# Ordering a one-core kernel's instructions by counted steps instead of by modelled engine times, and splitting the heads' norms into stages

## The chip, the cores and the metric

One Trainium2 chip, one of its cores. The metric is the device time of one execution in microseconds (us); the kernel before takes 3246.79 us as the median of 3 runs (3243.81 to 3249.26). The engines run their own instruction queues, each in program order: PE (TensorE; matmuls and, beside them, weight loads), ACT (ScalarE), DVE (VectorE), POOL (GpSimd) and SP, which here issues the plain loads. They meet through semaphores.

## What is computed

Two blocks over 512 tokens of width 1024, in float32. The first has a gated delta-rule layer and a stick-breaking attention layer, the second windowed attention and mLSTM side by side, then a gather of experts.

```python
# layer 1, end: per head (8 heads of 128), then the output product
o = _rms(o, o_gain) * silu(z);   y = o @ w_out
# layer 2, stick-breaking, 16 heads of 64, q and k normed per head
logits = q @ k.T * Dh ** -0.5
log_keep = where(s < t, log_sigmoid(-logits), 0)
after = sum(log_keep) - cumsum(log_keep)
o = where(s < t, exp(log_sigmoid(logits) + after), 0) @ v;  y = (o * silu(z)) @ w_out
# block 2, mLSTM, 8 heads, in chunks with a running state C, n, m
num = (q k^T * w_intra) v + w_inter * (C q);  den = ...
h = num / maximum(|den|, exp(-m));  hm = rmsnorm(h) * sigmoid(mo)
mixed = sigmoid(gate_a) * (att @ w_a) + sigmoid(gate_m) * (hm @ w_m);  x += mixed @ w_out
# then: x += experts(...), 16 rows of 1024 for each of 8 heads and each token
```

## The kernel before

All products with weights go through `linear` (L287): output tiles of 128 columns, each of 8 **k steps** (K tiles of 128), and each k step is three matmuls of 128x128 by 512 (high and low halves of the float32 operands, `products`); the eight tiles of the attention's branch (`mix_att`) take one plain float32 matmul per k step, which the trace shows as two. A weight tile is loaded by SP into one of two `raw` slots, split by ACT (`weight_split`) and POOL, and used up to two tiles later.

Everything that is not such a product (heads, norms, recurrences) is mixed into this stream by a planner on the host, `work_order` (L243), which writes one list of items. Every engine's program walks this list and emits its own part of each item, so the list fixes the order in every queue. Work beside the stream is written as Python generators: `tick` (L182) lets each running generator go on once, in the order in which they were started; `linear` calls it before every k step (or every `pace[0]` k steps); `alone` and `drain` call it without a k step.

What decides when a generator goes on is, before, a model of durations: `STEPS` (L109) gives each kind of item engine times, `add` and `takes` (L148, L155) book them on four engine clocks, and `when` and `job` (L159, L174) yield until the item's inputs would be ready by PE's clock, a k step being 0.705 us. Each step takes the time at which the one before it would end as `ready=t`.

The stages that the change touches, in order of time:
- **z and the recurrence** (L392 to L407): eight tiles of z, with the delta rule's four state steps for two halves of the heads, and eight loads and dots of modulation rows, beside them.
- **heads' norms** (L409): for each of the 8 heads `delta_norm_a` (ACT square, PE sum) and `delta_norm_b` (ACT `Ln` and `Exp`, DVE scale and gate, ACT copy to `x_high`, DVE difference to `x_low`). Then `out_a`: its first tile waits for `x_high` and `x_low` of each head in turn.
- **keys and values** (L437, L448): 16 tiles with `head_square`, `head_norm` and `turn`.
- **stick-breaking** (L462): 16 heads on two lanes, even heads on PSUM banks 0 to 2, odd ones on 3 to 5, beside eight tiles of q (one bank, 7) and eight of z (`sb_z`: ACT `Silu`, with a table load before and after). A head is `logits` (PE), `scale` (DVE), `abs` (ACT, two), `ln` (ACT), `keep` (DVE), `sums` (PE), `after` (DVE), `weights` (ACT), `values` (PE), `out` (DVE). `logits` wants all three banks of its lane, the first of which the `out` of the head before frees. Both lanes' generators run in every tick, the even one first.
- **out_b** (L502), with `square` and `square_sum` for the next norm (L310).
- **mLSTM** (L575, L580): `columns`, then 8 heads on two lanes: `decay`, `qk`, `inter`, `kw`, `floor`, four `state` steps, `den`, `inverse`, `square`, `norm`, beside 8 tiles of `ga`, 8 of `mix_att`, 8 of `gm`. Then `mix_ml` and `out_2`.

In the list before, the linear stretches of the stick-breaking stage end before the last four heads: after `logits` 12 and 13 and one k step no k step is left. In the mLSTM stage heads 0 and 1 go together, with one k step between their state steps, heads 2 to 6 one after another (23 k steps from `decay` 4 to `decay` 5), and head 7's states have no k step beside them.

The constants and rules of the model:

```python
    HOP, SLACK, LINEAR = 0.2, 0.05, 0.705
    def when(self, kind, ready):
        ...
            if start <= self.now() + early:
                return
            yield start - early
```

Of the kernel before, what the change touches and what calls it, by code (L numbers as in the profile page):

```python
# [16 lines left out]
D = 1024  # L17
# [85 lines left out]
class Order:  # L103
# [88 lines left out]

    def until(self, time):
        self.free["PE"] = max(self.free["PE"], time)

    def alone(self):
# [3 lines left out]
        if len(self.items) == before:  # L200
            self.until(soon if soon < math.inf else self.now() + 0.5)
# [41 lines left out]
def work_order():  # L243
# [74 lines left out]
    def squares_done(at):  # L318
        while ("square_sum", at, KT - 1) not in seen:
            o.alone()  # L320
# [68 lines left out]
    o.drain()  # L389
    o.add("settle", "delta")  # L390

    def recurrence(half):  # L392
        t = o.now()
        for j in range(TB):
            if j:
                yield from o.when("state_in", t)
                t = o.add("state_in", j, half, o.bank(0, 4), ready=t)
            yield from o.when("state_out", t)
            out = o.bank(0, 4)
            t = o.add("state_out", j, half, out, o.bank(0, 4) if j < TB - 1 else None, ready=t)  # L400
        seen.add(("recurred", half))

    o.add("late_silu")
    o.background(recurrence(0), recurrence(1), modulation(56, 64, True))
    linear(D, "h1", lambda i, bank: o.add("delta_z", i, bank, ready=o.now()))
    while ("recurred", 0) not in seen or ("recurred", 1) not in seen:
        o.alone()  # L407

    def gated_norm(h):  # L409
        t = o.now()  # L410
        yield from o.when("delta_norm_a", t)
        b = o.bank(0, 8)
        t = o.add("delta_norm_a", h, b, ready=t)
        yield from o.job("delta_norm_b", h, b, ready=t)
        seen.add(("o", h))

    o.add("exp_and_ln")
    o.background(*(gated_norm(h) for h in range(H)))
# [2225 lines left out]
```

## Time and profile before

| | us |
|---|---|
| median of 3 runs | 3246.79 |
| the profiled execution: time / span | 3247.91 / 3246.0 |
| PE busy | 2694.1 (83%) |
| DVE / ACT / POOL busy | 1642.7 / 986.5 / 1465.9 |
| granted TensorE clock, mean | 0.940 |
| window 490 to 618: z, recurrence, heads' norms | 128 |
| window 786 to 1072: stick-breaking | 286 |
| window 1437 to 1740: mLSTM | 303 |
| window 1900 to 3246: experts | 1346 |

The profile page gives one execution. A busy PE is one with a matmul in flight; how fast it goes is the granted clock, 1.0 for 2.4 GHz and 0.5 for 1.2 GHz. The last 1346 us are the experts' gathers, at 399 GB/s with the DMA engines busy all the time; the change doesn't touch them. Windows and timeline rows count us from the span's start; "[0.79 <-DVE s_o L2049]" is the engine's idle time before the row and what ended it.

### The profile page before, as it was taken

What the parts mean: (1) busy time and instruction counts of PE and PEld (TensorE: products, weight loads), DVE (VectorE), ACT (ScalarE), POOL (GpSimd) and SP (SyncE); (2) the same over time, 40 slices, a digit from 0 to 9 for tenths busy, and PEclk for the clock granted to TensorE, in tenths of its full rate; (3) what the DMA queues carried; (4) which work ended last, traced back from release to release, by engine and by line L of the source; (5) the groups of instructions that cost most, each with busy time, mean ns of one, the idle gap of its engine ahead of it and who ended that gap; (6) DMA issues with size and microseconds to landing.
All of it is one profiled execution on the core that took longest, in us unless ns stands there. A gap on an engine that the chain in (4) does not pass through costs nothing.

```text
span 3246.0 us, 27499 instructions
## 1 busy us (share of the span) xinstructions
PE 2694.1 (83%) x9628; PEld 1577.2 (49%) x9628; DVE 1642.7 (51%) x3060; ACT 986.5 (30%) x1796; POOL 1465.9 (45%) x1256
## 2 busy tenths in 40 slices
PE   4798889699997889999998867777777777777778
PEld 2576677366564667766466642223222222222223
DVE  4777543222333245322223388785884488444442
ACT  3544322344455244543142312111111111111111
POOL 1454222133110232220022357777777777777774
PEclk8899899799999899987998989999999999999999
DMA  5433003122110121120121269999999999999997
GB/s 200 133 117 117 20 1 109 41 72 72 33 39 13 56 65 59 54 65 20 39 71 53 78 241 409 409 409 405 409 401 409 409 409 394 409 409 410 409 409 311
DMA packets 183767, 664.54 MB, mean 205 GB/s; under 512 B 20176, under 2 KB 21584, under 8 KB 183504
## 3 DMA queue, kind: packets, MB, share of 16 engines
q0 software_dynamic: 147456, 536.94, 41.6%
q1 hardware_dynamic: 36176, 125.84, 12.1%
q8 instruction: 80, 1.31, 0.2%
q14 instruction: 55, 0.45, 0.0%
HBM read 660.60 MB, written 2.10 MB: 204 GB/s over the span
## 4 chain that ended last, share of the span: by engine, by line
PE 44%; DMA 23%; DVE 14%; POOL 10%; issue 5%; ACT 4%; SPq 0%; ACTq 0%; DVEq 0%; POOLq 0%
PE two_banks L953 22%; PE three_banks L953 21%; DMA late_rows<-in_down,p_misc 6%; DMA late_rows<-in_up,p_misc 6%; POOL late_rows L2443 5%; POOL early_rows L2443 5%; DMA early_rows<-in_up,p_misc 5%; DMA early_rows<-in_down,p_misc 2%; DMA raw<-in_w_ada_T 2%; DVE late_rows L2371 2%; DVE raw L1801 1%; DVE early_rows L2371 1%; DVE p_scr L1779 1%; DMA raw<-in_w_tiles 1%; PE three_banks L957 1%
## 5 line engine op out<-in xcount | busy, mean ns | idle before, releaser
L2411 POOL TENSOR_TENSOR w_low<-raw,w_high 128x1024 fp32r<-128x1024 f32 (+1 forms) x156 | 376.6, 2415 | 1259.0 <-ACT w_high L1343 1253.7
L953 PE MATMUL three_banks<-late_rows,p_misc 128*128 128x512 f32 x1088 | 536.3, 620 | 160.8 <-DMA late_rows<-in_up,p_misc 123.3
L953 PE MATMUL three_banks<-early_rows,p_misc 128*128 128x512 f32 x960 | 470.8, 618 | 150.7 <-DMA early_rows<-in_up,p_misc 105.0
L953 PE MATMUL two_banks<-x_high,w_high 128*128 128x512 f32 x1168 | 519.2, 444 | 40.2 <-ACT s_q L1343 10.6
L953 PE MATMUL two_banks<-x_high,w_low 128*128 128x512 f32 x1168 | 476.1, 408 | 0.0
L953 PE MATMUL two_banks<-x_low,w_high 128*128 128x512 f32 x1168 | 475.9, 407 | 0.0
L2371 DVE CUSTOM_DVE_ANT_0 late_rows<-late_rows,two_banks 128x1024 f32<-128x1024 f32 x272 | 329.4, 1218 | 221.9 <-DMA late_rows<-in_down,p_misc 221.9
L953 PEld LDWEIGHTS three_banks<-late_rows,p_misc 128*128 128x128 f32 x1088 | 189.4, 191 | 498.9 <-DMA late_rows<-in_up,p_misc 312.5
L2371 DVE CUSTOM_DVE_ANT_0 early_rows<-early_rows,two_banks 128x1024 f32<-128x1024 f32 x240 | 290.7, 1217 | 195.3 <-DMA early_rows<-in_down,p_misc 185.8
L953 PEld LDWEIGHTS three_banks<-early_rows,p_misc 128*128 128x128 f32 x960 | 167.0, 191 | 439.6 <-DMA early_rows<-in_up,p_misc 272.7
L1343 ACT ACTIVATE p_misc<-const,p_misc 128x128 f32<-128x128 f32 x512 | 190.3, 398 | 617.4 <-PE three_banks L953 589.2
L2443 POOL DMA_INDIRECT late_rows<-in_up,p_misc x272 | 265.3, 975 | 85.5 <-issue 57.0
L2443 POOL DMA_INDIRECT late_rows<-in_down,p_misc x272 | 256.2, 942 | 102.8 <-issue 61.1
L953 PEld LDWEIGHTS two_banks<-x_high,w_high 128*128 128x128 f32 x1168 | 228.2, 195 | 132.9 <-issue 72.5
L2443 POOL DMA_INDIRECT early_rows<-in_up,p_misc x240 | 233.6, 973 | 75.0 <-issue 51.8
L2443 POOL DMA_INDIRECT early_rows<-in_down,p_misc x240 | 228.6, 952 | 79.7 <-issue 52.9
L953 PEld LDWEIGHTS two_banks<-x_low,w_high 128*128 128x128 f32 x1168 | 229.6, 197 | 61.7 <-issue 16.3
L953 PEld LDWEIGHTS two_banks<-x_high,w_low 128*128 128x128 f32 x1168 | 228.1, 195 | 56.4
L1343 ACT ACTIVATE w_high<-raw 128x1024 fp32r<-128x1024 f32 (+1 forms) x156 | 162.1, 1040 | 98.3 <-DMA raw<-in_w_tiles 56.6
L2421 POOL TENSOR_TENSOR g_ltm<-g_lt,const 128x512 f32<-128x512 f32 x48 | 68.4, 1438 | 130.2 <-DVE small L1949 68.3
L953 PE MATMUL three_banks<-s_flat,const 128*128 128x128 f32 (+3 forms) x304 | 84.0, 430 | 14.9 <-DVE s_flat L1787 13.3
L1343 ACT ACTIVATE p_misc<-p_misc 128x16 f32<-128x16 f32 (+2 forms) x39 | 8.7, 224 | 263.4 <-DVE p_misc L2371 188.4
(331 smaller groups left out, 3252.4 us busy)
## 6 DMA issues: line engine op xcount, KB each, us to landing
raw<-in_w_tiles SPq DMA_DIRECT2D x162, 512.0 KB, 3.5
raw<-in_w_ada_T SPq DMA_DIRECT2D x48, 512.0 KB, 3.6
late_rows<-in_down,p_misc POOLq DMA_INDIRECT x272, 13.9
late_rows<-in_up,p_misc POOLq DMA_INDIRECT x272, 14.3
early_rows<-in_down,p_misc POOLq DMA_INDIRECT x240, 13.7
early_rows<-in_up,p_misc POOLq DMA_INDIRECT x240, 14.0
xT<-in_xT SPq DMA_DIRECT2D x1, 2048.0 KB, 11.0
g_q<-in_w_ada_T SPq DMA_DIRECT2D x1, 2048.0 KB, 16.2
```

The source lines that it names most:

```text
L953: return e.matmul(o, l, r, start=start, stop=stop)
L957: return e.transpose(o, i, ident[part, part])
L1343: return e.activation(o, i, func, **k)
L1779: return e.tensor_tensor(o, a, b, op)
L1801: return e.tensor_tensor_reduce(row, row, c, 1.0, 0.0, ALU.mult, ALU.add, o)
L2371: e.tensor_tensor_reduce(row, row, two_banks, 1.0, 0.0, ALU.mult, ALU.add, chosen[j % 2]["dots"][:, m:m + 1]).then_inc(*dve.done(("down", ...
L2411: e.tensor_tensor(low, raw_tile(slot, n), high.bitcast(F32), ALU.subtract).then_inc(*pool.done(("weights", m), ("raw_free", slot, use)))
L2421: e.tensor_tensor(v3(ltm), v3(lt), per_block(cst("levels", level)), ALU.mult).then_inc(*pool.done(("ltm", h, level)))
L2443: e.indirect_dma_start(row_slot(slot), None, A[name], bass.IndirectOffsetOnAxis(ap=chosen[j % 2]["idx"].bitcast(U32)[:, m:m + 1], axis=0)) ...
```

## The change

The planner gets a second clock, `self.clock`, that counts k steps: a linear item adds its k steps, some kinds of items add a fixed number from a new table `WORK`, `alone` adds 1 when nothing was added. `until_clock` yields until that clock has reached a number.

- `linear` ticks after each `pace[0]` k steps and once more after the tile's `after`, where it ticked before each; the number of ticks per tile is the same, but the one at a tile's border now comes ahead of the next tile's `weight_split` and load.
- z and `out_a` run with `pace` 4, `out_b`, mLSTM and the products after it with 2. The recurrence is one generator that adds one half's state step per tick.
- The heads' norms: all eight `delta_norm_a` first, then `delta_norm_b` of head h followed by the new `delta_norm_c` of head h-1; the copy to `x_high` and the difference to `x_low` move from b to c.
- `head_square` follows its tile by 3 counted steps, `turn` and `square_sum` by one tick.
- Stick-breaking and mLSTM heads wait by counted steps after their last PE item instead of by modelled times. Delta-rule chunks, attention and the sigmoids stay with the model.

```diff
@@ -131,8 +131,12 @@
+    WORK = {"stick_logits": 3, "stick_sums": 7.5, "stick_values": 3, "head_square": 1.5, "turn": 1.7,
+            "ml_decay": 1.6, "ml_qk": 1.3, "ml_inter": 1.6, "ml_kw": 1.7, "ml_floor": 1.6, "ml_state": 2,
+            "ml_square": 1.3}
-        self.items, self.running = [], []
+        self.items, self.running, self.clock = [], [], 0
@@ -148,6 +152,7 @@
+        self.clock += where[2] - where[1] if kind == "linear" else self.WORK.get(kind, 0)
@@ -190,6 +195,11 @@
+    def until_clock(self, clock):
+        while self.clock < clock:
+            yield
@@ -198,6 +208,7 @@
+            self.clock += 1
@@ -288,12 +299,16 @@
         for i in range(n // P):
             m = weights()
             bank = o.bank(lo, hi)
-            for k in range(0, KT, pace[0]):
+            at = 0
+            for k in range(pace[0], KT, pace[0]):
+                o.add("linear", m, at, k, x, i == 0, bank, landed[m])
                 o.tick()
-                o.add("linear", m, k, k + pace[0], x, i == 0, bank, landed[m])
+                at = k
+            o.add("linear", m, at, KT, x, i == 0, bank, landed[m])
             if tiles[m][3]:
                 busy[landed[m][0]] = False
             after(i, bank)
+            o.tick()
     def modulation(first, end, late):
         for tile in range(first, end):
@@ -308,16 +323,17 @@
     def squares(at, i, bank):
-        ended = o.add("square", at, i, ready=o.now() + 1)
+        o.add("square", at, i)
         def add():
-            yield from o.job("square_sum", at, i, bank, ready=ended)
+            yield
+            o.add("square_sum", at, i, bank)
             seen.add(("square_sum", at, i))
         o.background(add())
     def squares_done(at):
         while ("square_sum", at, KT - 1) not in seen:
-            o.alone()
+            o.tick()
@@ -387,37 +403,36 @@
         for name in "qkv":
             linear(P, "h1", lambda i, bank: o.background(silu(name, h, o.add("conv", name, h, bank, ready=o.now()))))
+    pace[0] = 4
     o.add("settle", "delta")
...
+    def recurrence():
         for j in range(TB):
...
+            for half in range(2):
+                if j:
+                    o.add("state_in", j, half, o.bank(0, 4))
+                yield
+            for half in range(2):
+                out = o.bank(0, 4)
+                o.add("state_out", j, half, out, o.bank(0, 4) if j < TB - 1 else None)
+                yield
+        seen.add("recurred")
     o.add("late_silu")
...
+    o.background(recurrence(), modulation(56, 64, True))
+    linear(D, "h1", lambda i, bank: o.add("delta_z", i, bank))
+    while "recurred" not in seen:
+        o.tick()
     o.add("exp_and_ln")
...
+    norm_banks = [o.bank(0, 8) for _ in range(H)]
+    for h in range(H):
+        o.add("delta_norm_a", h, norm_banks[h])
+    for h in range(H + 1):
+        if h < H:
+            o.add("delta_norm_b", h, norm_banks[h])
+        if h:
+            o.add("delta_norm_c", h - 1)
@@ -435,23 +451,28 @@
     o.add("norm_kv", squares1)
     def normed(what, lo, hi):
...
+        def post(i):
+            yield from o.until_clock(o.clock + 3)
             b = o.bank(lo, hi)
...
+            o.add("head_square", what, i, b)
+            yield
+            o.add("head_norm", what, i, b)
+            yield from o.until_clock(o.clock + 4)
+            seen.add((what, i))
         def evac(i, bank):
...
+            o.add("head_copy", what, i, bank)
+            o.background(post(i))
...
@@ -460,39 +481,49 @@
     def stick_breaking(h, lane):
...
+        while ("sb_q", h // 2) not in seen:
         own = lambda: [o.that_bank(3 * lane + i) for i in range(3)]
...
         a = own()
...
+        o.add("stick_logits", h, lane, a)
+        sent = o.clock
+        o.add("stick_scale", h, lane, a)
+        yield from o.until_clock(sent + 2)
+        o.add("stick_abs", h, lane)
+        yield from o.until_clock(sent + 6)
+        o.add("stick_ln", h, lane)
+        yield from o.until_clock(sent + 8)
+        o.add("stick_keep", h, lane)
+        yield from o.until_clock(sent + 11)
         b = own()
...
+        o.add("stick_sums", h, lane, b)
+        sent = o.clock
+        yield
+        o.add("stick_after", h, lane, b)
+        yield from o.until_clock(sent + 2)
+        o.add("stick_weights", h, lane)
+        yield from o.until_clock(sent + 5)
         c = o.that_bank(3 * lane)
...
+        o.add("stick_values", h, lane, c)
+        sent = o.clock
+        yield
+        o.add("stick_out", h, lane, c)
+        seen.add(("stick", h))
+        yield from o.until_clock(sent + 2)
     linear(D, "hq", normed("sb_q", 6, 7), 7, 8)
...
+    def sb_gate(i):
+        while ("stick", 2 * i) not in seen or ("stick", 2 * i + 1) not in seen:
...
+        o.add("sb_gate", i)
     def sb_z(i, bank):
...
+        o.add("sb_z", i, bank)
+        o.background(sb_gate(i))
+    while ("sb_q", KT - 1) not in seen:
     linear(D, "hq", sb_z)
@@ -500,11 +531,14 @@
     squares2 = o.that_bank(4)
     def sb_out(i, bank):
-        o.add("add_gated", 2, i, bank, ready=o.now())
+        o.add("add_gated", 2, i, bank)
         squares(2, i, squares2)
+    pace[0] = 2
     linear(D, "o2", sb_out)
+    pace[0] = 4
     o.add("settle", "layer3")
+    pace[0] = 1
@@ -568,46 +611,56 @@
     linear(D, "h3", sigmoid_of("mo"))
     o.add("settle", "mlstm")
+    pace[0] = 2
     o.add("ml_gates", weights(), *gate_banks)
...
+    o.add("ml_rows", *gate_banks)
     def columns():
...
+        yield from o.until_clock(o.clock + 14)
+        o.add("ml_columns", o.bank(4, 6), o.bank(4, 6))
         o.add("settle", "mlstm2")
+        seen.add("columns")
     def mlstm(h, lane):
...
+        while "columns" not in seen:
         mine = lambda: o.bank(3 * lane, 3 * lane + 3)
...
+        o.add("ml_decay", h, lane, mine())
+        yield from o.until_clock(o.clock + 2)
+        o.add("ml_qk", h, lane, mine())
+        yield
         o.add("ml_inter", h, lane, mine())
+        yield
         o.add("ml_kw", h, lane, mine())
...
+        yield
+        o.add("ml_floor", h, lane, mine())
+        yield from o.until_clock(o.clock + 2)
         num, den = o.that_bank(3 * lane + 1), o.that_bank(3 * lane + 2)
         for j in range(TB):
...
+            last = j == TB - 1
+            o.add("ml_state", h, lane, j, num, den, None if last else o.that_bank(3 * lane))
+            if not last:
+                yield from o.until_clock(o.clock + 1)
+        o.add("ml_den", h, lane, den)
+        sent = o.clock
+        yield
+        o.add("ml_inverse", h, lane)
+        yield from o.until_clock(sent + 7)
         b = o.that_bank(3 * lane)
...
+        o.add("ml_square", h, lane, num, b)
+        yield
+        o.add("ml_norm", h, lane, b)
+        yield
...
@@ -1511,6 +1564,8 @@
                     *act.done(("bank", *bank)))
                 previous()
                 f(g_dec[:, h], g_dec[:, h], ACT.Exp, scale=-0.5).then_inc(*act.done(("o_rstd", h)))
+            def delta_norm_c(h):
                 e.wait_ge(*at["o_gated", h])
                 f(x_high[:, h], g_o[:, h], ACT.Copy).then_inc(*act.done(("x_high", "o1", h)))
@@ -1984,6 +2039,8 @@
                 e.wait_ge(*at["z", h])
                 previous()
                 tt(g_o[:, h], g_o[:, h], g_z[:, h], ALU.mult).then_inc(*dve.done(("o_gated", h)))
+            def delta_norm_c(h):
                 split_x("o1", h, g_o[:, h])
             def add_gated(s, i, bank):
```

The lines that this takes the place of in the heads of the stages stand in the code above; `token_major` changes in the same manner, with one tick in place of the modelled wait.

## Rows read from the trace of the kernel before

**Rows 1.** The page, its part 2: the granted clock in 40 slices

```profile
PEclk8899899799999899987998989999999999999999
```

**Rows 2.** Windows: busy us (instructions) by engine, then granted clock, DMA share, GB/s

```profile
core 0: us, PE busy (x) PEld busy (x) DVE busy (x) ACT busy (x) POOL busy (x), PEclk, DMA share, GB/s
490.00:566.00 76.00, 70.22 (x400) 60.67 (x400) 23.93 (x33) 20.55 (x28) 17.13 (x8) 0.98 0.33 111
566.00:618.00 52.00, 20.86 (x34) 8.10 (x35) 17.09 (x24) 20.99 (x34) 1.84 (x1) 0.54 0.07 20
786.00:1072.00 286.00, 249.65 (x927) 160.72 (x928) 95.88 (x83) 144.70 (x146) 37.96 (x16) 0.93 0.09 30
1371.00:1417.00 46.00, 46.00 (x198) 34.82 (x197) 5.54 (x8) 27.13 (x41) 14.88 (x8) 1.00 0.28 82
1437.00:1740.00 303.00, 282.34 (x948) 171.16 (x948) 85.24 (x133) 95.09 (x149) 37.68 (x16) 0.82 0.13 42
```

**Rows 3.** Timeline of one head's norm: start, us, engine, line, tiles, idle before

```profile
566.32 0.63 ACT L1343 ACTIVATE g_dec<-g_q 128x512 f32<-128x512 f32 x1
567.09 2.04 PE L953 MATMUL three_banks<-g_dec,const 128*128 128x512 f32 x2 [2.77 <-ACT g_dec L1343]
569.17 0.69 ACT L1343 ACTIVATE g_dec<-three_banks,const 128x512 f32<-128x512 f32 x1 [2.23 <-PE three_banks L953]
569.89 0.63 ACT L1343 ACTIVATE g_dec<-g_dec 128x512 f32<-128x512 f32 x1
570.55 0.75 DVE L1787 SCALAR_TENSOR_TENSOR g_q<-g_q,param,g_dec 128x512 f32<-128x512 f32 x1 [10.98 <-ACT g_dec L1343]
571.41 0.69 DVE L1779 TENSOR_TENSOR g_q<-g_q,g_z 128x512 f32<-128x512 f32 x1
572.13 0.63 ACT L1343 ACTIVATE x_high<-g_q 128x512 fp32r<-128x512 f32 x1 [1.61 <-DVE g_q L1779]
572.79 0.69 DVE L1779 TENSOR_TENSOR x_low<-g_q,x_high 128x512 fp32r<-128x512 f32 x1 [0.69 <-ACT x_high L1343]
```

**Rows 4.** Tile g_z: the gates of all heads' norms, first and last start

```profile
L1779 DVE TENSOR_TENSOR g_q<-g_q,g_z x8: 692/693/693, 571.4 to 615.8; 128x512 f32<-128x512 f32 x8
```

**Rows 5.** Windows of the stick-breaking stage, columns as in rows 2

```profile
901.00:1005.00 104.00, 103.81 (x410) 68.67 (x411) 37.10 (x32) 64.59 (x59) 18.98 (x8) 0.98 0.13 41
1005.00:1072.00 67.00, 44.24 (x142) 24.73 (x141) 23.70 (x22) 26.85 (x27) 0.00 (x0) 0.85 0.00 0
```

**Rows 6.** Timeline of PE in that stage: logits 12 and 13, sums, logits 15

```profile
1005.34 4.03 PE L953 MATMUL three_banks<-s_q,s_k 64*128 64x512 f32 x16
...
1020.16 10.92 PE L953 MATMUL three_banks<-s_flat,const 128*128 128x512 f32 x36 [9.90 <-DVE s_flat L1787]
...
1039.66 2.42 PE L953 MATMUL three_banks<-s_q,s_k 64*128 64x512 f32 x8 [0.79 <-DVE s_o L2049]
```

**Rows 7.** Timeline of DVE there: two scales, and the out of head 13

```profile
1007.80 3.10 DVE L1787 SCALAR_TENSOR_TENSOR s_flat<-three_banks,s_mask 128x1280 f32<-128x1280 f32 x2 [2.55 <-PE three_banks L953]
...
1038.91 0.69 DVE L2049 COPY s_o<-three_banks 64x512 f32<-64x512 f32 x1 [0.81 <-PE three_banks L953]
```

**Rows 8.** Timeline of ACT there: a z tile's end, abs of two heads, ln of two

```profile
1010.30 0.60 ACT L1343 ACTIVATE s_z<-two_banks 128x512 f32<-128x512 f32 x1 [7.84 <-PE two_banks L953]
1010.92 1.28 ACT L1346 ACT_TABLE_LOAD   x1
1012.21 5.03 ACT L1343 ACTIVATE s_flat<-s_flat 128x1280 f32<-128x1280 f32 x4
1017.15 2.60 ACT L1343 ACTIVATE s_flat<-s_flat,const 128x1280 f32<-128x1280 f32 x2
```

**Rows 9.** Windows of the mLSTM stage: heads 0 and 1, head 4, head 7

```profile
1437.00:1488.00 51.00, 49.53 (x144) 30.39 (x144) 12.88 (x23) 12.45 (x20) 7.45 (x4) 0.56 0.10 31
...
1575.00:1608.00 33.00, 32.95 (x107) 16.06 (x105) 9.32 (x16) 5.03 (x8) 0.00 (x0) 1.00 0.13 43
...
1713.00:1740.00 27.00, 15.81 (x44) 10.00 (x44) 6.08 (x11) 8.76 (x16) 0.00 (x0) 0.51 0.00 0
```

**Rows 10.** Timeline of PE, inside head 4: eight k steps of the attention's branch

```profile
1595.77 7.13 PE L953 MATMUL two_banks<-a_out,raw 128*128 128x512 f32 x16
```

More of the change, by code:

```diff
@@ L389, in work_order @@
     o.drain()
+    pace[0] = 4
     o.add("settle", "delta")
-    def recurrence(half):
-        t = o.now()
+    def recurrence():
         for j in range(TB):
[L395 to L401, printed above, removed]
-    o.add("late_silu")
[L404 to L415, printed above, removed]
-    o.add("exp_and_ln")
-    o.background(*(gated_norm(h) for h in range(H)))
-    while not all(("o", h) in seen for h in range(H)):
-        o.alone()
+            for half in range(2):
[7 more added lines that the diff above has]
+        seen.add("recurred")
+    o.add("late_silu")
+    o.background(recurrence(), modulation(56, 64, True))
+    linear(D, "h1", lambda i, bank: o.add("delta_z", i, bank))
+    while "recurred" not in seen:
+        o.tick()
+    o.add("exp_and_ln")
+    norm_banks = [o.bank(0, 8) for _ in range(H)]
[6 more added lines that the diff above has]
+            o.add("delta_norm_c", h - 1)
     squares1 = o.that_bank(4)
@@ L482, in stick_breaking @@
-        ends["stick", h] = yield from o.job("stick_out", h, lane, c, ready=t)
+        o.add("stick_logits", h, lane, a)
[8 more added lines that the diff above has]
+        yield from o.until_clock(sent + 11)
+        b = own()
+        o.add("stick_sums", h, lane, b)
@@ L485, in work_order @@
     linear(D, "hq", normed("sb_q", 6, 7), 7, 8)
-    def sb_gate(i, t):
-        while ("stick", 2 * i) not in ends or ("stick", 2 * i + 1) not in ends:
+    def sb_gate(i):
+        while ("stick", 2 * i) not in seen or ("stick", 2 * i + 1) not in seen:
             yield
-        yield from o.job("sb_gate", i, ready=max(t, ends["stick", 2 * i], ends["stick", 2 * i + 1]))
+        o.add("sb_gate", i)
     def sb_z(i, bank):
-        o.background(sb_gate(i, o.add("sb_z", i, bank, ready=o.now())))
@@ L527, in evac, with token_major, post @@
             o.background(post(i, o.add("head_copy", what, i, bank, ready=o.now())))
+        return evac
+    def token_major(what):
+        def post(i, t):
+            yield from o.when("turn", t)
+            o.add("turn", what, i, o.bank(4, 6), ready=t)
+        def evac(i, bank):
+            o.background(post(i, o.add("turn_copy", what, i, bank, ready=o.now())))
         return evac
@@ L570, in work_order @@
     o.add("settle", "mlstm")
+    pace[0] = 2
     gate_banks = o.that_bank(4), o.that_bank(5)
     o.add("ml_gates", weights(), *gate_banks)
-    rows = o.add("ml_rows", *gate_banks, ready=o.now())
+    o.add("ml_rows", *gate_banks)
     def columns():
-        yield from o.when("ml_columns", rows)
-        ends["columns"] = o.add("ml_columns", o.bank(4, 6), o.bank(4, 6), ready=rows)
+        yield from o.until_clock(o.clock + 14)
+        o.add("ml_columns", o.bank(4, 6), o.bank(4, 6))
         o.add("settle", "mlstm2")
+        seen.add("columns")
@@ L597, in mlstm @@
-        t = yield from o.job("ml_den", h, lane, den, ready=t)
-        t = yield from o.job("ml_inverse", h, lane, ready=t)
-        yield from o.when("ml_square", t)
+            last = j == TB - 1
[7 more added lines that the diff above has]
+        yield from o.until_clock(sent + 7)
@@ L600, in mlstm @@
         b = o.that_bank(3 * lane)
-        t = o.add("ml_square", h, lane, num, b, ready=t)
-        ends["ml", h] = yield from o.job("ml_norm", h, lane, b, ready=t)
+        o.add("ml_square", h, lane, num, b)
+        yield
+        o.add("ml_norm", h, lane, b)
+        yield
     o.background(columns(), *(in_turn(mlstm, range(n, H, 2), n) for n in range(2)))
     linear(D, "h3", sigmoid_of("ga"))
-    linear(D, "att", lambda i, bank: o.add("mix_att", i, bank, ready=o.now()))
+    linear(D, "att", lambda i, bank: o.add("mix_att", i, bank))
```

44 lines of the change are left out of this document (8 added, 36 removed).

## Prediction

> **What bounds the kernel now.** I read the granted clock over the span first, then windows cut at the stages' ends, then the timeline inside the stages that the change reorders. The experts' 1346 us are bound by gathers and only start earlier or later. Before them the kernel is bound by PE, in three ways that cost differently. In the linear stretches PE is dense at the upper clock: 198 matmuls in 46.00 us, so a k step of three takes 0.70 us [rows 2]. In the heads' norms (566 to 618) PE has 20.86 us of work in 52 and everything waits for one chain per head. In stick-breaking PE is idle for 286 - 249.65 = 36.35 us, and in mLSTM only for 303 - 282.34 = 20.66 us, but there the granted clock is 0.82 [rows 2], while the page shows 0.9 in most slices before the experts [rows 1]. Of the clock each row gives the granted share alone; 0.5 is 1.2 GHz, 1.0 is 2.4 GHz.
>
> All estimates below are made against the profiled execution, 3247.91 us, which is 1.12 above the median.
>
> **Heads' norms: -25.** Before, one head runs ACT square, PE sum, ACT Ln and Exp, DVE scale and gate, ACT copy, DVE difference, and ACT takes the next head's square only after the copy. The gates start at 571.4 and 615.8 for the first and last of 8, so a head costs 44.4 / 7 = 6.34 us [rows 4], and the first square to the last difference is some 51.5 us. After, ACT has eight squares of about 0.55, then per head Ln 0.72 (569.17 to 569.89), Exp 0.66, copy 0.55: 1.93 us. DVE has scale 0.86 (570.55 to 571.41), gate 0.72, difference 0.70: 2.28 us, the larger. The copy of head h-1 stands behind the Exp of head h and its gate was done a head earlier, so it doesn't wait; PE's sums, 2.04 each and partly overlapped, go ahead of the Ln they feed [rows 3]. First square to last difference becomes 4.5 + 1.4 + 8 x 2.28 + 0.7 = 25 us, a gain of 26.5. PE then starts `out_a`'s other tiles after thin work, and some five k steps at the lower clock, 0.6 more each, are no longer hidden: +2. I take -25, bounds -28 and -21. Next late is DVE.
>
> **z and the recurrence: -3.** PE is idle 76 - 70.22 = 5.8 us there [rows 2]. With four k steps between state steps no state step waits; but the last one comes after z's last tile, so its 1 us and its copy lie ahead of the squares. Bounds -6 and +2. The eight loads and dots of modulation rows need two ticks each and there are 17; one that slips lies beside `out_a`.
>
> **Stick-breaking: +18.** The overhead before, in three parts: 36.35 idle in all, of which 22.8 in 1005 to 1072 and 0.2 in 901 to 1005 [rows 5], leaving 13.4 before 901. In the tail the clock of 0.85 costs up to another 10 of the 67 us. Together about 48. The counted order removes the tail: I follow its rules through one pair of heads. The even head's `logits` are sent at clock S, the odd ones' in the same tick at S + 3. One k step per tick follows: `abs` at S+4 and S+5, `ln` at S+6, even `keep` at S+8, odd `ln` at S+9; at S+11 even `sums`, odd `keep` and odd `sums` (to S+26). A k step later even `after`, `weights`, `values` and odd `after`, `weights`; a k step later even `out`, odd `values`; a k step later the next pair's. So a pair takes 38 counts with 27 of its own and 11 k steps, a little fewer while `head_square` counts too; eight pairs fit in the 128, and z's last k steps run after the last head. No tail.
>
> But two waits come up in every pair. First: in the tick that starts a pair, the even lane adds `logits`, `scale`, and only then the odd lane its previous `out`, `logits`. DVE so has the even `scale` ahead of the `out` that frees the odd lane's bank. A scale starts 2.46 us after its logits start (1005.34 to 1007.80) and takes 1.55 (half of 3.10), PE goes on 0.75 after the out's start (1038.91 to 1039.66) [rows 6, 7]; odd logits start 4.7 us after the even ones, which are 2.0 long (half of 4.03): 2.7 us idle. Second: odd scale then ends at 8.7, and ACT, in order, does even abs (2.5), odd abs from 8.7 to 11.3, then even ln (1.3), half of each row of rows 8; DVE's keep ends at 14.2. PE is through odd logits and eight k steps at 6.75 + 5.6 = 12.4, so `sums` waits 1.9. Third, a z tile's end puts 0.60 + 1.28 us [rows 8] and a weight split into ACT's queue: by where it falls in the pair 0 to 4.8 us of delay, about 2 a pair over the positions. With 1 for the clock after such gaps: 2.7 + 1.9 + 2 + 1 = 7.6 a pair, 8 pairs less the first pair's 2.7 = 58. Then 4 where the planner waits for the last q without k steps, and 4 after z's last tile (Silu, table load, first copies). 66 against 48: +18. Bounds: 0 if half of the waits are hidden, +35 if ACT's queue delays twice as much.
>
> **mLSTM: -30.** Work at the upper clock: a k step of the attention's branch takes 7.13 / 8 less the overlap of its matmuls, 0.87 [rows 10]; head 4's 33 us at clock 1.00 [rows 9] hold 23 of them, 20 us, so a head costs 13. From 1437 on: 8 x 13 + 112 k steps x 0.70 + 64 x 0.87 = 238, against 303: 65 of overhead, of which 20.66 idle and the rest clock (0.18 x 303 = 55 at most). The counted order: both heads of a pair in every tick, two k steps after each tick; decay, qk, inter, kw, floor, four states, then three ticks to `square` and two more: 26 k steps a pair, 104 for four pairs. From k step 16 that ends at 120 of 192, so head 7's tail (27 us with 15.81 busy at clock 0.51 [rows 9]) goes. Idle left: `square` behind den, inverse and a sigmoid on ACT, 2 to 3 us in two pairs; 5 for the last gate's sigmoid and the first copies; 1 at columns: 11. The clock: heads 0 and 1 before run their states with one k step between two of them, and PE is busy 49.53 of 51 us at 0.56, where head 4 with two k steps after one state keeps 1.00 [rows 9]. After, there are two k steps after two states, between these. I take a lost clock of 24 us (6 a pair): 238 + 11 + 24 = 273, -30. Bounds: -54 if none is lost, 0 if as much is lost as now.
>
> At this place the Trainium skill has a rule on reading such a row: "Trainium Kernel Development and Optimization", Performance Expectations, calls matmul busy time a bad metric for the distance to the roofline, as matmuls are pipelined. By busy time mLSTM could give back its 20.66 idle us at most, and the sum would be 20 higher. The trace agrees with the rule here: 49.53 of 51 busy at 0.56.
>
> **The rest: +6.** `square_sum` in `out_b` and `out_2` now follows its tile by two k steps, 1.4 us, and its chain (DVE 0.75, ACT 0.63 [rows 3], semaphores) takes 1.7: 0.3 in each of 16 tiles, +5; `turn` one k step after its copy, +1. The tick at a tile's border, moved ahead of `weight_split`, changes the ACT, POOL and SP order of every stage by one split that is wanted two tiles later: 0, with 5 either way for the delta-rule stage, whose modelled times shift.
>
> Sum: -25 - 3 + 18 - 30 + 6 = -34. 3247.91 - 34 = 3213.9; on the scale of the median **3213**.
>
> **The rivals.**
> 1. The clock in the pairs doesn't recover and only the idle time goes, -10 instead of -30: 3233. For it: 0.56 with paired heads.
> 2. No loss in stick-breaking (the waits lie under ACT work that PE would wait for anyway, bound 0) and little lost clock (-50): 3175. For it: the whole tail of 22.8 idle us goes.
> 3. Slower: PE stays at the lower clock through all four paired sections. Each is 26 us of heads and 24 k steps, 43 us. Heads 0 and 1 took 51 us where 26 + 9 k steps are 32, a factor 1.55; 43 becomes 67, four times 24 is 96 in place of the 24 taken: 3213 + 72 = 3285. It decides from 24 + 34 = 58 us of lost clock, 14.5 a pair. Against it: every tick brings two k steps.
>  The clock-gate page, "TensorE: Matmul & The Clock Gate", Part 1, says that the default is throttled and activity releases it. By that rule paired sections that keep PE active would be released; the row of heads 0 and 1, busy and at 0.56, shows that busy alone isn't it.
> 4. The norms stay serial, because some wait in b still ends with the copy: 3238. The diff leaves b no such wait.
>
> **How the numbers follow.** Forecast 0.50 (own range 3195 to 3230), rival 1 0.18, rival 2 0.16, rival 3 0.12, rival 4 0.04. Two tenths of a per cent, about what a measurement of this kernel can tell from no change, are 6.5 us. Faster: 0.50 + 0.13 + 0.16 + 0.02 = 0.81; within 0.09 (the ends of rivals 1, 3 and 4); slower 0.10. The range 3175 to 3260 leaves out half of rival 2 and most of rival 3.
>
> **What would show it.** Norm gates 2.3 us apart instead of 6.34. In stick-breaking, idle PE ahead of each odd `logits`, ended by DVE's `out`, of 2.7 us, and no stretch without k steps at the end; if the stage is shorter than 286, the pair's waits were wrong. In mLSTM four equal sections, mean clock about 0.9; the forecast falls if it stays near 0.6 there. Anything over 5 us in attention, kv or before 490 would be a step that I don't have.

## The result, and the profile after

The changed kernel takes **3174.87 us** (median of 4 runs, 3172.17 to 3182.48) against 3245.44 before: a ratio of 0.978, 95% interval 0.977 to 0.980, 70.6 us less. The forecast was 3213, 34 less, in a range of 3175 to 3260. The profiled execution took 3173.57 us, with a span of 3171.8 against 3246.0.

The products of three matmuls a k step, from the delta rule's q, k and v to `out_2`, come in the same order and number in both kernels: 1168 k steps in 146 tiles, numbered from 0, all of them in both traces (`mix_att`, the gates and the experts' queries aren't counted). So the first matmul of tile n is the same work in both, and cutting at those starts gives stages of equal content, which windows at fixed times don't. Starts in us from the span's start, profiled executions:

| from | before | after | difference | forecast |
|---|---|---|---|---|
| start to the last matmuls of the last delta-rule chunk | 488.5 | 500.0 | +11.5 | 0 |
| to tile 40: z, recurrence, heads' norms, `out_a` | 183.2 | 147.4 | -35.8 | -28 |
| 40 to 56: keys and values | 106.3 | 111.3 | +5.0 | +1 |
| 56 to 72: q, z, stick-breaking | 293.7 | 275.7 | **-18.0** | **+18** |
| 72 to 80: `out_b` | 59.6 | 60.8 | +1.2 | +2.5 |
| 80 to 112: attention, six tiles of mo | 269.5 | 268.1 | -1.4 | 0 |
| 112 to 136: two tiles of mo, mLSTM and its branches, six of `mix_ml` | 374.8 | 335.5 | **-39.3** | **-30** |
| 136 to 144: two tiles of `mix_ml`, six of `out_2` | 51.7 | 53.4 | +1.7 | +2.5 |
| 144 to the end: two tiles of `out_2`, experts | 1418.7 | 1419.6 | +0.9 | 0 |

The sum is -74.2, the difference of the spans. The page's clock row answers to [rows 1]; the three slices at 8 in front are the delta rule's, the fourth, from 1824 us on, the first of the experts', and all between them, mLSTM's too (7 and 8 before), are at 9:

```profile
PEclk8989989999999999999999989999999999999999
```

The same three stages as windows cut at the tiles, columns as in [rows 2]. First the kernel before:

```profile
488.50:671.70 183.20, 140.44 (x636) 105.45 (x634) 49.63 (x71) 56.91 (x81) 38.12 (x16) 0.85 0.23 75
778.00:1071.70 293.70, 256.26 (x944) 164.15 (x944) 103.46 (x95) 148.85 (x152) 37.96 (x16) 0.93 0.09 29
1400.80:1775.60 374.80, 351.87 (x1241) 222.05 (x1240) 105.35 (x170) 120.37 (x181) 59.16 (x25) 0.85 0.15 47
```

and the kernel after:

```profile
500.00:647.40 147.40, 132.66 (x635) 104.84 (x635) 49.08 (x71) 56.17 (x81) 38.48 (x16) 0.96 0.30 93
758.70:1034.40 275.70, 255.66 (x944) 162.45 (x944) 102.31 (x95) 148.60 (x146) 37.92 (x16) 0.97 0.10 31
1363.30:1698.80 335.50, 314.13 (x1242) 201.49 (x1241) 98.98 (x170) 119.90 (x181) 58.27 (x25) 0.96 0.17 52
```

Read busy and idle apart. In the norms' stage idle PE falls from 42.8 to 14.7 us, and 7.8 us of busy time go with the clock (0.85 to 0.96). In stick-breaking it is idle time alone, 37.4 to 20.0. In mLSTM idle time hardly moves, 22.9 to 21.4; the same 1240 or so matmuls are busy for 37.7 us less, at a clock of 0.96 instead of 0.85. So the largest gain is one that no count of idle time shows.

The gates of the heads' norms, which answer to [rows 4], are 13.8 / 7 = 1.97 us apart instead of 6.34:

```profile
L1834 DVE TENSOR_TENSOR g_q<-g_q,g_z x8: 692/693/693, 577.6 to 591.4; 128x512 f32<-128x512 f32 x8
```

In stick-breaking the pairs don't look as predicted. Three in a row, as windows:

```profile
832.50:859.00 26.50, 25.22 (x96) 15.30 (x95) 10.89 (x9) 13.59 (x14) 2.36 (x1) 1.00 0.07 20
859.00:885.50 26.50, 25.22 (x96) 15.30 (x95) 10.89 (x9) 13.59 (x14) 2.36 (x1) 1.00 0.07 21
885.50:912.00 26.50, 25.22 (x96) 15.30 (x95) 10.89 (x9) 13.59 (x14) 2.36 (x1) 1.00 0.07 20
```

Their busy times are equal to the hundredth of a microsecond, with 1.28 us idle at full clock. PE in one of them (start, us, engine, line, tiles, idle before):

```profile
832.89 2.42 PE L1006 MATMUL three_banks<-s_q,s_k 64*128 64x512 f32 x8
...
839.14 2.42 PE L1006 MATMUL three_banks<-s_q,s_k 64*128 64x512 f32 x8
...
844.63 4.56 PE L1006 MATMUL three_banks<-s_flat,const 128*128 128x512 f32 x18 [0.78 <-DVE s_flat L1842]
...
857.71 1.10 PE L1006 MATMUL two_banks<-s_z,const 128*128 128x512 f32 x2 [0.50 <-ACT s_z L1396]
```

Even `logits` start at 832.89, odd ones at 839.14, 6.25 us later; between them lie the odd head's `values` and two k steps, and no wait. A pair takes 8 k steps, not 11. In the list the 1.5 counts of `head_square`, added in a tick between two of the lanes' steps, let the even lane go on one tick ahead of the odd one in the second pair, and so in each pair while there are q tiles. Only the first and the last pair have both `logits` in one tick; in the last, which has an `out` ahead, the predicted wait stands, 2.31 us for the 2.7 worked out:

```profile
966.66 2.42 PE L1006 MATMUL three_banks<-s_q,s_k 64*128 64x512 f32 x8
971.39 4.21 PE L1006 MATMUL three_banks<-s_q,s_k 64*128 64x512 f32 x6 [2.31 <-DVE s_o L2106]
```

### The profile page after: what moved, and what is told of

Its sections match the earlier page's. It is cut to its first block, busy times and chain, and to the rows that moved or that the text cites. A ratio compares the mean times of both kernels' runs of the same rounds, so it can differ in the third digit from the quotient of the medians.

```text
span 3171.8 us, 27499 instructions
## 1 busy us (share of the span) xinstructions
PE 2652.7 (84%) x9628; PEld 1550.1 (49%) x9628; DVE 1631.6 (51%) x3060; ACT 987.6 (31%) x1796; POOL 1461.5 (46%) x1256
## 4 chain that ended last, share of the span: by engine, by line
DMA 21%; PE 15%; POOL 8%; DVE 7%; issue 4%; ACT 1%; ACTq 0%; DVEq 0%; POOLq 0%
PE three_banks L1006 9%; PE two_banks L1006 6%; DMA early_rows<-in_up,p_misc 6%; DMA late_rows<-in_up,p_misc 6%; DMA late_rows<-in_down,p_misc 5%; POOL late_rows L2500 4%; DMA early_rows<-in_down,p_misc 4%; POOL early_rows L2500 4%; DVE late_rows L2428 2%; DVE early_rows L2428 1%; DVE p_scr L1834 1%; DVE p_misc L2394 0%; DVE p_misc L2337 0%; DMA raw<-in_w_tiles 0%; DVE p_misc L2343 0%
## 5 line engine op out<-in xcount | busy, mean ns | idle before, releaser
L1006 PE MATMUL two_banks<-x_high,w_high 128*128 128x512 f32 x1168 | 510.3, 437 | 48.9 <-DVE x_low L1834 14.7
L2500 POOL DMA_INDIRECT late_rows<-in_up,p_misc x272 | 265.5, 976 | 85.2 <-issue 59.1
L2478 POOL TENSOR_TENSOR g_ltm<-g_lt,const 128x512 f32<-128x512 f32 x48 | 66.9, 1410 | 107.4 <-PE three_banks L1006 60.8
## 6 DMA issues: line engine op xcount, KB each, us to landing
xT<-in_xT SPq DMA_DIRECT2D x1, 2048.0 KB, 10.9
```

The source lines that it names most:

```text
L1006: return e.matmul(o, l, r, start=start, stop=stop)
L2478: e.tensor_tensor(v3(ltm), v3(lt), per_block(cst("levels", level)), ALU.mult).then_inc(*pool.done(("ltm", h, level)))
L2500: e.indirect_dma_start(row_slot(slot), None, A[name], bass.IndirectOffsetOnAxis(ap=chosen[j % 2]["idx"].bitcast(U32)[:, m:m + 1], axis=0)) ...
```

## The experiments

**The locked lanes.** Was the order wrong, or the prices of its waits? One entry taken out of the table gives the order that the prediction derived:

```diff
-    WORK = {..., "stick_values": 3, "head_square": 1.5, "turn": 1.7,
+    WORK = {..., "stick_values": 3, "turn": 1.7,
```

> The changed kernel with one entry less in the table of counted work: head_square counts 0 instead of 1.5. The list of stick-breaking then has the order that the prediction derived: logits, scale of the even head, out, logits, scale of the odd head in one tick, in all pairs. In the changed kernel the two lanes run apart and a pair takes 26.5 us with 1.3 us of idle PE. From the first k step of tile 56 to that of tile 72 the changed kernel takes 275.7 us, before 293.7. Theory A: the prediction's two waits were right for that order and only the order was derived wrongly: PE idle 2.3 to 2.7 us ahead of each odd logits, ended by DVE's out, and 1.9 to 3.2 ahead of the even sums, in seven pairs: 30 to 41 us more, 306 to 317 for this stretch, and 3205 to 3216 in all. Rival B: the waits are hidden by work that PE would wait for anyway (the lower bound of the prediction): the stretch takes 270 to 284 and the time is 3170 to 3184.

Measured 3234.59 us (ratio to before 0.997, 0.996 to 0.998); tiles 56 to 72 take 329.9 us, 54.2 more than in the changed kernel and more than either theory said. The wait ahead of odd `logits` is there in all seven pairs behind the first and is 2.31 us in each. PE's `logits` of two pairs, the DVE rows between them, and windows of the stretch, of the third wait and of what follows it:

```profile
844.39 2.42 PE L1006 MATMUL three_banks<-s_q,s_k 64*128 64x512 f32 x8
849.12 3.00 PE L1006 MATMUL three_banks<-s_q,s_k 64*128 64x512 f32 x8 [2.31 <-DVE s_o L2106]
...
887.21 2.42 PE L1006 MATMUL three_banks<-s_q,s_k 64*128 64x512 f32 x8
891.94 4.63 PE L1006 MATMUL three_banks<-s_q,s_k 64*128 64x512 f32 x8 [2.31 <-DVE s_o L2106]
```

```profile
846.85 1.49 DVE L1842 SCALAR_TENSOR_TENSOR s_flat<-three_banks,s_mask 128x1280 f32<-128x1280 f32 x1 [5.74 <-PE three_banks L1006]
848.37 0.69 DVE L2106 COPY s_o<-three_banks 64x512 f32<-64x512 f32 x1
```

```profile
757.60:1087.50 329.90, 285.34 (x945) 179.55 (x945) 105.86 (x95) 146.95 (x146) 39.23 (x16) 0.87 0.08 26
...
889.70:892.00 2.30, 0.06 (x1) 0.06 (x1) 2.15 (x2) 0.81 (x1) 0.00 (x0) 0.95 0.00 0
892.00:900.00 8.00, 8.00 (x16) 5.25 (x17) 2.15 (x2) 3.57 (x4) 0.00 (x0) 0.50 0.00 0
```

The `out` (848.37) stands behind the even `scale` (846.85) on DVE, as predicted. What was sized wrongly is what comes after the wait: the same eight matmuls take 4.63 us instead of 2.42, and the granted clock is 0.50 (1.2 GHz) in the 8 us from 892. Of the 54.2 us, 24.5 are idle time (44.56 against 20.04) and 29.7 are busy time for the same work. Theory A holds for the place of this wait. Its other one, ahead of the even `sums`, comes in two pairs only (1.88 and 4.68 us); instead, PE waits twice for ACT's square of a q tile:

```profile
862.12 2.04 PE L1006 MATMUL two_banks<-s_z,const 128*128 128x512 f32 x2 [3.88 <-ACT s_z L1396]
...
939.67 2.04 PE L1006 MATMUL two_banks<-s_z,const 128*128 128x512 f32 x2 [3.80 <-ACT s_z L1396]
```

Of some 86 us at a granted clock of 0.50 in this stretch (17 in the changed kernel), 61 set in within 2 us of the end of one of the seven waits; the rest lies elsewhere, some of it behind these two. All in all the price is 1.3 to 1.8 times what theory A put on it.

**The lanes held apart.** The locked kernel with a rule that sets the distance:

```diff
+    sent_last = [-100]
...
+        yield from o.until_clock(sent_last[0] + 6)
         a = own()
         o.add("stick_logits", h, lane, a)
-        sent = o.clock
+        sent = sent_last[0] = o.clock
...
-        yield from o.until_clock(sent + 11)
+        yield from o.until_clock(sent + 12)
```

> The kernel of the locked lanes (head_square counts 0) with a rule of its own that holds the lanes apart: logits of either lane are not added before 6 counted steps after the last logits, and sums 12 instead of 11 steps after their logits. Theory A: only the distance of the lanes matters; no odd logits stands directly behind an even one, the idle 2.31 us ahead of each odd logits go, and with them the clock's loss behind them: the stretch from tile 56 to 72 goes from 329.9 back to 270 to 282, the time from 3234.6 to 3169 to 3181. Rival B: what helped was another effect of the 1.5 counts (fewer k steps per pair, more left for the end): the stretch stays over 300 and the time over 3200.

Measured 3183.55 us, 2.5 over the range; tiles 56 to 72 take 281.4, inside it, at a clock of 0.98:

```profile
758.60:1040.00 281.40, 256.31 (x945) 159.23 (x945) 106.33 (x95) 147.34 (x146) 39.17 (x16) 0.98 0.10 30
```

So 48.5 of the 54.2 us come back with the distance (and `sums` one count later); B falls. The rule's 6 counts are not as good as the order that came about by itself (275.7): the trace has waits of up to 3.3 us ahead of `sums`.

**One k step between thin steps.** In mLSTM, is it the spacing that lifts the clock?

```diff
     o.add("settle", "mlstm")
-    pace[0] = 2
```

> The changed kernel with one k step instead of two after each tick in the mLSTM stage (branch ga, mix_att and gm ahead of the product with hm): pairs of heads with one k step between two state steps, as heads 0 and 1 had before at a granted clock of 0.56. Order of the items and their number are otherwise the same; a pair spans some 18 k steps instead of 26. Theory A: the share of k steps between the thin steps sets the clock: the granted clock over the four pairs falls from 0.95 to 0.75 or lower and the stage gets 40 to 65 us longer (heads 0 and 1 before: 51 us for what takes 32 at the upper clock, 19 lost a pair): 3215 to 3240. Rival B: the low clock of heads 0 and 1 before came from the thin stretch just ahead of them, not from the spacing: the clock in the pairs stays at 0.90 or over and the time within 8 us of 3175.

Measured 3220.94 us (ratio 0.993, 0.991 to 0.995), inside the range of theory A. The four pairs of heads, in the changed kernel and, in the second fence, here:

```profile
1402.50:1606.00 203.50, 193.99 (x744) 112.74 (x745) 70.69 (x120) 59.72 (x97) 11.32 (x5) 0.95 0.11 34
```

```profile
1400.10:1600.00 199.90, 180.51 (x642) 106.63 (x641) 59.58 (x107) 55.22 (x90) 11.25 (x5) 0.79 0.05 17
```

The same heads take as long with 100 matmuls fewer beside them: the clock falls from 0.95 to 0.79, not quite to the 0.75 named, and idle time rises from 9.5 to 19.4 us. Rival B, that the clock stays at 0.90, falls. The spacing is the main cause; about a fifth of the 46 us is idle time. What starts the low clock this run doesn't separate from what keeps it: its three long stretches at 0.50 (24, 20 and 34 us) each set in within 7 us of a wait of 2.3 to 3.7 us. In the kernel before, heads 0 and 1 have such a stretch, 34 us from 1451 on, with no wait of even a microsecond in the 13 us ahead of it.

**The norms alone**, in the kernel before:

```diff
-    o.background(*(gated_norm(h) for h in range(H)))
...
+    for h in range(H):
+        o.add("delta_norm_a", h, norm_banks[h])
+    for h in range(H + 1):
+        if h < H:
+            o.add("delta_norm_b", h, norm_banks[h])
+        if h:
+            o.add("delta_norm_c", h - 1)
+    o.until(max(o.free.values()))
...
```

> The kernel before with the heads' norms alone changed: all eight squares and sums first, then Ln, Exp, scale and gate of head h ahead of the copy and the difference of head h-1. The list behind the norms has the order of the kernel before. Theory A (the prediction's): gates 2.0 to 2.3 us apart, and the gain of the norms holds by itself: 25 to 29 us, 3216 to 3220. Rival B: a part of it depends on the changed recurrence ahead of it, whose last state step leaves PE at the upper clock (granted 0.80 over the norms after, 0.56 before): 18 to 24 us, 3221 to 3227.

Measured 3212.41 us, 33.5 below before and below both ranges; in the profile the stage to tile 40 takes 154.3 us, 28.9 less than before. That is A's place, with more gain; 5 us of the rest lie between tiles 56 and 72, where the list is that of before, and have no explanation here. The other 6.9 us of -35.8 belong to z and the recurrence.

**The tick at a tile's border**, put back ahead of each k step up to the last delta-rule chunk:

```diff
             for k in range(pace[0], KT, pace[0]):
+                if first[0]:
+                    o.tick()
                 o.add("linear", m, at, k, x, i == 0, bank, landed[m])
-                o.tick()
+                if not first[0]:
+                    o.tick()
...
```

> The changed kernel with one part undone: up to the last delta-rule chunk the planner ticks ahead of each k step again, so that the tick at a tile's border comes behind the next tile's weight split and load; the rest of the list keeps the changed order. In the changed kernel z's first k step starts at 501.0, before at 494.0, so 7 us were lost ahead of z. Theory A: the order at the borders is the whole cause: z's first k step starts at 494 (plus or minus 2) and the time is some 7 below the changed kernel, 3168. Rival B: the 7 us come from something else than this order (a difference between executions): it stays at 499 to 503 and the time at 3172 to 3178.

Measured 3163.9 us (ratio 0.975, 0.973 to 0.976), 11 below the changed kernel. z's first k step starts at 485.9, 8 us earlier than A said; 4.6 of them are there because A's 494.0 forgot that the changed recurrence lets four of z's k steps go first. It holds beyond this run: that step starts at 498.7 to 505.0 in the six profiles with the changed recurrence and the new place of the tick, and at 485.9 to 491.6 in the four with the old place. A holds for the cause: up to the last chunk matmul PE is busy for nearly the same time in all three (before, changed, and this one, within 5 us), and its idle time is 98.8, 109.4 and 99.1 us:

```profile
0.00:488.50 488.50, 389.71 (x2147) 307.79 (x2148) 308.80 (x443) 197.51 (x311) 171.18 (x103) 0.90 0.30 98
```

```profile
0.00:500.00 500.00, 390.57 (x2147) 308.06 (x2148) 310.30 (x443) 197.50 (x311) 167.72 (x103) 0.90 0.29 95
```

```profile
0.00:485.00 485.00, 385.86 (x2148) 306.50 (x2149) 307.80 (x443) 197.48 (x311) 170.92 (x103) 0.90 0.30 98
```

The mechanism is in the lists. Before, the first chunk's first step comes after 78 k steps. With the tick ahead of the split the modelled times shift, it comes after 96, and there and after 144 the planner waits for heads with no k step left to give: between 154.3 and 176.8 and between 260.1 and 295.6 us no k step starts in the trace, where before the longest such stretch among these tiles is 10.9 us.

**Keys and values.** 

```diff
-            yield from o.until_clock(o.clock + 3)
+            yield from o.until_clock(o.clock + (4 if what == "sb_k" else 3))
...
         def post(i):
             yield
+            yield
             o.add("turn", what, i, o.bank(4, 6))
```

> The changed kernel with head_square of the keys 4 counted steps behind its tile instead of 3, and turn two ticks behind instead of one; the list from the q tiles on is unchanged. In the changed kernel tiles 40 to 56 (keys and values) take 111.3 us, before 106.3; ahead of each keys' sum PE waits for ACT, which has the copy (0.60), the next weight tile's split (1.05) and the square (0.62) in a row, 2.3 us, where three k steps are 2.1. Theory A: that is the whole of the 5 us: 105.5 to 107 for the stretch and 3167 to 3172 in all. Rival B: the sums cost more for another reason (their weights' load, their place among the k steps): 110 to 112, and the time of the changed kernel.

Tiles 40 to 56 take 106.4 us, in A's range; they take 106.3 or 106.4 in all four kernels with this place and 111.2 or 111.3 in the six profiles with the other. ACT and PE of one key tile in the changed kernel:

```profile
664.01 0.60 ACT L1396 ACTIVATE s_k<-two_banks 128x512 f32<-128x512 f32 x1 [2.15 <-PE two_banks L1006]
...
664.50 1.05 ACT L1396 ACTIVATE w_high<-raw 128x1024 fp32r<-128x1024 f32 x1
...
665.45 0.62 ACT L1396 ACTIVATE s_z<-s_k 128x512 f32<-128x512 f32 x1
...
666.18 0.30 PEld L1006 LDWEIGHTS three_banks<-s_z,const 128*128 128x128 f32 x2 [0.55 <-ACT s_z L1396]
```

The weight tile's split stands between copy and square, and PE's weight load for the sum waits 0.55 us. But this is only half of it: a key tile goes from 6.85 to 6.47 us, 2.6 us in eight, and a value tile, whose `turn` stood one k step behind its copy, from 6.33 to 6.05, 2.3 us in eight. The time is 3173.8 us, hardly below 3174.87; in this profile the stage from tile 112 to 136 took 4 us longer, as the next run shows.

**The changed kernel again.**

> The changed kernel itself, once more, beside the runs that are compared with it: 3172 to 3182 as before. What it tells: the mLSTM stretch from tile 112 to tile 120 took 102.3 us in the first execution of it and 107.3 in the two experiments whose order is the same there. If it takes 107 here, the first execution had 5 us of luck with the clock; if 102, the order ahead of it decides.

3176.55 us, and 102.3 for tiles 112 to 120 (two of mo, six of ga). With the same list in that stage, five profiles have 102.2 to 102.4 us and three 107.3 (the border tick, the locked lanes, the later keys). In all of them PE first waits 5.69 us ahead of the first `decay`, a wait that the change has brought, since DVE's copy of `columns` stands behind two gates of ga:

```profile
1404.35 0.69 DVE L1842 SCALAR_TENSOR_TENSOR m_ga<-two_banks,m_ga 128x512 f32<-128x512 f32 x1 [2.67 <-ACT m_ga L1396]
1404.96 0.28 DVE L2234 COPY small<-three_banks 128x32 f32<-128x32 f32 x2
1405.29 2.07 PE L1006 MATMUL three_banks<-rows,const 8*128 8x512 f32 x2 [5.69 <-DVE small L2234]
```

Only the clock after that differs, 0.87 or 0.81 over the 35.5 us that begin 39.2 behind the start of tile 112:

```profile
1402.50:1438.00 35.50, 32.71 (x144) 21.70 (x145) 11.84 (x22) 8.87 (x14) 6.55 (x3) 0.87 0.18 60
```

```profile
1398.30:1433.80 35.50, 32.71 (x134) 21.61 (x134) 11.45 (x21) 8.86 (x14) 6.56 (x3) 0.81 0.18 60
```

The first row is of the changed kernel, the second of the later keys. The Trainium skill ("TensorE: Matmul & The Clock Gate", Part 1) says that how many matmuls run slowly after a kernel's start differs from run to run. No run here shows this for one kernel: the two profiles of the changed kernel both have 102.3 us, and the 5 us lie between kernels whose lists differ only ahead of this stage. That the order ahead of it decides, as the expectation has it, is no more than possible on two profiles.

**All mends, three mends, and a later first pair.**

> All that was found put together: border ticks as before the change up to the last delta-rule chunk (11 us in the first experiment), head_square 4 steps behind all its tiles and turn two ticks behind (5 us in keys and values), square_sum four k steps behind its tile in out_b and out_2 (1.3 and 1.7 us), and lanes held apart by a rule (6 steps; sums 13 steps behind logits), which should take the 0.78 and 0.50 us of idle PE in each pair and the 2.31 and 3.19 us of the last and the first pair: 8 us or so. Expected 3146 to 3158. If it is not under 3160, the rule that holds the lanes apart costs what the waits cost.

3165.14 us: over the range. The rule that holds the lanes apart (here with `sums` 13 counts behind and q's squares one later) makes tiles 56 to 72 287.0 us instead of 275.7, and so takes back 11 us of what the other mends give. Without it, with the border tick, the later keys and `square_sum` two k steps later (one more `yield` where `pace[0]` is 2):

> The changed kernel, its own order of stick-breaking kept, with three places mended: border ticks as before the change up to the last delta-rule chunk (first experiment: z's first k step at 485.9 in place of 501.0), head_square 4 counted steps behind the keys' tiles and turn two ticks behind (106.4 us in place of 111.3 for tiles 40 to 56), square_sum four k steps behind its tile in out_b and out_2 (57.8 in place of 60.8 to 62.4 and 51.6 in place of 53.4 in the experiment with all mends). Sum: 11 + 5 + 3 + 2 = 21 us under the changed kernel: 3150 to 3159, the upper end where mLSTM takes its longer course of 107 us for tiles 112 to 120. Rival: the gains are given back further on (the experts' gathers start by what is loaded, not by PE): 3164, the time of the first experiment.

**3152.84 us**, ratio to before 0.971 (0.970 to 0.973), the fastest of the study with the next one; the rival falls, an earlier start of the experts is an earlier end. Last, the 5.69 us of idle PE:

```diff
+        if h < 2:
+            yield from o.until_clock(o.clock + 8)
         mine = lambda: o.bank(3 * lane, 3 * lane + 3)
```

> The kernel of the three mends, with the first pair of mLSTM heads 8 counted steps behind columns instead of directly behind. In the changed kernel PE stands idle 5.69 us there, ended by DVE's copy of columns, which is queued behind two gates of ga that wait for ACT, and the granted clock behind it is 0.87 (0.81 in another execution), in the last pairs 1.00. Theory A: the idle time goes, and with it the slow first pair: tiles 112 to 120 from 102 to 107 us down to 95 to 97 less nothing for the moved work (the same k steps), the time 6 to 11 us under that of the three mends. Rival B: the low clock comes from the heads' thin work, not from the gap: only the 5.7 us of idle go, the clock over the first pair stays at 0.81 to 0.87.

3152.92 us: nothing gained. The wait shrinks to 3.18 us (a gate of ga on DVE still holds a bank), the clock over the next 47 us is 0.96, but then it falls to 0.87 over 40 us, and the waits for ACT in the pairs are 12.3 us, against 5.3 in the changed kernel. Both theories fall: idle time and low clock moved, and their sum stayed.

## Why the prediction was wrong

**Heads' norms (-25): right in kind, some 4 us short.** One chain per head became a pipeline at 1.97 us, not 2.28: the sum of DVE's pitches had taken start-to-start times of a chain that waits, where back to back the three operations of a head take 2.06 us, and no difference stands between the first two gates. The +2 for cold k steps isn't seen: `out_a` takes 60.1 us after, 59.1 before, and 59.8 with the norms alone.

**z and the recurrence (-3):** -6.9 by difference, just beyond the bound of -6.

**Stick-breaking (+18): the wrong sign, and the step that failed is the order.** The prediction followed one pair by the counts, let `head_square` pass with "a little fewer", and took that pair for all. 1.5 counts in the right tick set the lanes one tick apart. The locked lanes show that the first wait was right in its place (DVE's `out` behind `scale`) and nearly in its size (2.31 for 2.7: odd `logits` start 4.73 us behind the even ones, as worked out, but these take 2.42 and not 2.0). They also show what was wrong even for that order: the second wait comes in two pairs and not in each, and the "1 for the clock" is 29.7 us in eight pairs, 3.7 each. So for the order that it had derived the forecast would have been too low (36 us over before, where it said 18), and for the real order it was 36 too high. Rival 2 gave 3175 and the measured time is 3174.87, but not by its mechanism: the waits were not hidden, they were not there.

**mLSTM (-30): right mechanism, two terms mis-sized.** Idle time was to fall by 10 and fell by 1.5, not least for the 5.69 us behind `columns`, where 1 was taken; lost clock was taken as 24, against 303 - 238 - 20.66 = 44 before, and the busy time fell by 37.7, so some 6 remain. The experiment with one k step shows that the two k steps after each tick keep the clock up, which is what rival 3 doubted. The two terms err in opposite directions, so that -39.3 lies as near to -30 as it does in part by luck.

**The rest (+6).** `square_sum` cost 1.2 us in `out_b` (2.6 in the second profile of the same kernel: 62.1 against 59.6 before) and 1.7 in the stage that has six tiles of `out_2`, where 2.5 each were taken. Two steps were missing: in keys and values (+5) ACT's queue had the split between copy and square, so that three counted steps, 2.1 us, are less than the 2.3 of ACT (2.6 us), and `turn`, put at 1, cost 2.3; and in the delta-rule stage (+11.5) the tick's place was given 5 either way, where it sets how early the chunks start.

**Slips in the sums**, none of which changes this account: five k steps at 0.6 are 3 and not 2; 36.35 idle and 10 for the clock are 46 and not 48; and the 20 us by which the sum would be higher by busy time go with the 10 of idle time that were expected, where with the 20.66 named it would be 9.

**What stays open:** why the same wait is followed by a longer or a shorter slow stretch, what part of the locked lanes' low clock the waits for ACT have, and why the norms alone gained 5 us in a stage whose list they don't change.

## What to carry to other kernels

When an order comes from counters, write the list out and read several periods of it: one period derived hides that a small count elsewhere shifts two lanes against each other. Price a wait of PE with the slow matmuls behind it, and look for a stage's gain in busy time at the granted clock as well as in idle time. An order that is good by accident should be held by a rule, but the rule has to be measured: here two of them were worse than the accident.

## What the runs showed of the hardware

A wait of 2.31 us on PE was followed, in the locked lanes, by eight matmuls that took between 3.00 and 4.63 us instead of 2.42, and in the window quoted by 8 us at a granted clock of 0.50: the matmuls behind it can cost as much again as the wait. And thin matmuls leave the clock up or not by what stands between them: over the four pairs of heads, with two k steps after each pair of state steps 0.95, with one 0.79 (and with twice the idle time).
